# Stick-breaking of the mixed tile between the items of the first slot, through one pipeline with three score buffers

### Which function is being tuned?

```python
def stick_breaking_block(q, k, v, q_pos, k_pos):
    z = jnp.einsum('bhqd,bhkd->bhqk', q, k).astype(jnp.float32) * (SB_DH ** -0.5)
    valid = k_pos[None, :] < q_pos[:, None]
    log_fail = jnp.where(valid, jax.nn.log_sigmoid(-z), 0.0)
    after = lax.cumsum(log_fail, axis=3, reverse=True) - log_fail
    a = jnp.where(valid, jnp.exp(jax.nn.log_sigmoid(z) + after), 0.0)
    return jnp.einsum('bhqk,bhkd->bhqd', a, v.astype(jnp.float32)).astype(v.dtype)
```

### What was edited?

The own block, the four halo pairs and the eight sample blocks become 13 entries, placed one by one ahead of the first 13 items of slot 0. All 45 entries pass through one loop with three pairs of score banks (0, 2 and 5; bank 7 for the mixed outputs): at step m TensorE does the scores of entry m+2, the sums of m and the values of m-1; ScalarE the softplus of m+1 and the weights of m; VectorE the carry of item m and the running sums inside m+1. The halo's buffers hold one head pair each, two of them in turn, so its chain of sums runs once per pair instead of once per two. Two of the three fences go. The queries of slot 0 are loaded ahead of the caches, and the memory tokens and their weights after the last mixed entry. The diff is cut; it goes from the buffers and the order of work to TensorE, ScalarE, VectorE and GpSimd.

```diff
 GAM = [1.0 - 2.0 ** (-5.0 - h) for h in range(4)]
 NM = 96
-RINGS = {"pj": (0, 1), "tp": (2, 3), "sc": (4,), "ro": (6,), "halo": (7,), "z": (0, 2), "o": (4,), "os": (6, 7),
-         "zs": (0, 2, 4), "d": (5, 6, 7), "d3": (5, 6, 7, 0, 1, 2, 3, 4)}
-WIDE = {"sc", "z", "zs"}
+RINGS = {"pj": (0, 1), "tp": (2, 3), "sc": (4,), "ro": (6,), "halo": (7,), "z": (0, 2), "o": (4,), "os": (7,),
+         "z1": (0, 2, 5), "d": (5, 6, 7), "d3": (5, 6, 7, 0, 1, 2, 3, 4)}
+WIDE = {"sc", "z", "z1"}
 HR = 12
 
...
-    sb_o = pb.at
     SPT, ATT, R = ([pb([128, 2, 512], BF16) for _ in range(2)] for _ in range(3))
-    SPH, ATH, RH = (piece(sb_o + 4096 * i, [128, 4, 512], BF16) for i in range(3))
+    pd = Place(d_p)
+    SPH, ATH, RH = ([pd([128, 2, 512], BF16) for _ in range(2)] for _ in range(3))
+    pd = Place(d_h)
+    SPS, ATS, RS = ([pd([128, 2, 512], BF16) for _ in range(2)] for _ in range(3))
     pd = Place(d_n)
     SPO, ATO = pd([128, 512], BF16), pd([128, 512], BF16)
     pd = Place(d_x)
     CK, CV = [pd([128, 2048], BF16) for _ in range(2)], [pd([128, 16, 128], BF16) for _ in range(2)]
...
     PLAN = [("init",), ("unit", 0), ("mproj",)] + [("unit", u) for u in range(1, 9)] + [("mret",)]
-    PLAN += [("sqt", 0), ("halo",), ("sample",), ("sb", 0)]
-    for k in range(len(ITEMS[0])):
-        PLAN += [("u", 0, k), ("v", 0, k)]
-        if k == len(ITEMS[0]) - 3:
+
+    AUX = [("own",)] + [("h", c) for c in range(4)] + [("s", n) for n in range(8)]
+    FIRST = []
+    for i, it in enumerate(ITEMS[0]):
+        FIRST += [AUX[i]] if i < len(AUX) else []
+        FIRST += [("sb", i)]
+    NF = len(FIRST)
+    LAST_AUX = FIRST.index(AUX[-1])
+
+    def at_first(m):
+        return FIRST[m] if 0 <= m < NF else ("none",)
+
+    PLAN += [("sqt", 0)]
+    for m in range(-2, NF + 1):
+        PLAN += [("first", m)]
+        if m == LAST_AUX + 1:
+            PLAN += [("aux_done",)]
+        if m == NF - 2:
             PLAN += [("sqt", 1)]
...
+        def aux_scores(kind, n=0):
...
+        def aux_sums(kind, n=0):
...
+            elif kind == "h":
+                b, x = bank("zh", n), n % 2
+                pe.wait_ge(*after("sp", "h", n))
+                for hp in range(2):
+                    pe.matmul(PS[:, b + hp, :], NEGU8, SPH[x][:, hp, :], start=False, stop=False, skip_group_check=True)
+                pe.wait_ge(*after("rh", n))
+                for hp in range(2):
+                    ins = pe.matmul(PS[:, b + hp, :], NEGO8, RH[x][:, hp, :], start=False, stop=True, skip_group_check=True)
+                ins.then_inc(*full_mark("zh", n))
+            else:
+                c, s, b, x = n // 2, n % 2, bank("zs", n), n % 2
+                pe.wait_ge(*after("sp", "s", n))
+                for hp in range(2):
+                    pe.matmul(PS[:, b + hp, :], NEGU8, SPS[x][:, hp, :], start=False, stop=False, skip_group_check=True)
+                    q0 = hp * 256 + c * 64 + s * 32
+                    pe.matmul(PS[:, b + hp, :], NEGO8[0:64, :], SPO[0:64, q0:q0 + 32].unsqueeze(1).to_broadcast([64, 16, 32]),
+                              start=False, stop=False, skip_group_check=True)
+                pe.wait_ge(*after("rs", n))
+                for hp in range(2):
+                    ins = pe.matmul(PS[:, b + hp, 32:512], NEGO8, RS[x][:, hp, 32:512], start=False, stop=True, skip_group_check=True)
+                ins.then_inc(*full_mark("zs", n))
...
+        def aux_values(kind, n=0):
...
+        def first(m):
+            if m == -2:
+                pe.wait_ge(*after("fence", "b"))
+            kind, *a = at_first(m + 2)
+            if kind == "sb":
+                if a[0] == 0:
+                    pe.wait_ge(*after("sqt", 0))
+                scores(ITEMS[0][a[0]])
+            elif kind != "none":
+                aux_scores(kind, *a)
+            kind, *a = at_first(m)
+            if kind == "sb":
+                sb_sums(0, a[0])
+            elif kind != "none":
+                aux_sums(kind, *a)
+            kind, *a = at_first(m - 1)
+            if kind == "sb":
+                sb_values(0, a[0])
+            elif kind != "none":
+                aux_values(kind, *a)
...
-            b = claim("z", "z", *it["job"])
+            b = claim("z" if it["job"][0] else "z1", "z", *it["job"])
...
-            if k + 2 < len(ITEMS[s]):
+            if s and k + 2 < len(ITEMS[s]):
                 scores(ITEMS[s][k + 2])
...
+        def aux_softplus(kind, n=0):
+            z, sp, _, rows, key, _ = aux_parts(kind, n)
+            exp_of(z, rows, *key)
+            if n >= 2:
+                act.wait_ge(*full("z" + kind, n - 2))
+                act.wait_ge(*after("r" + kind, n - 2))
+            softplus_of(z, sp, rows, *key)
...
+        def first(m):
+            if m == -2:
+                act.wait_ge(*after("fence", "b"))
+                act.wait_ge(*after("consts"))
+            kind, *a = at_first(m + 1)
+            if kind != "none" and m >= 0:
+                act.wait_ge(*sp_of(at_first(m)))
+            if kind == "sb":
+                exp_of(z_of(ITEMS[0][a[0]]), 128, *ITEMS[0][a[0]]["job"])
+                sb_softplus(0, a[0])
+            elif kind != "none":
+                aux_softplus(kind, *a)
+            kind, *a = at_first(m)
+            if kind == "sb":
+                sb_weights(0, a[0])
+            elif kind != "none":
+                aux_weights(kind, *a)
...
+        def aux_sums(kind, n=0):
...
-            for r in range(2):
-                if r:
-                    dve.wait_ge(*full("zh", 1))
-                dve.memset(RH[:, :, :], 0.0).then_inc(*mark("rh_zero", r))
-                dve.wait_ge(*after("rh_zero", r))
-                dve.wait_ge(*after("sp", "h", 2 * r))
-                dve.wait_ge(*after("sp", "h", 2 * r + 1))
+            elif kind == "h":
+                if n >= 2:
+                    dve.wait_ge(*full("zh", n - 2))
+                dve.memset(RH[x], 0.0).then_inc(*mark("rh_zero", n))
+                dve.wait_ge(*after("rh_zero", n))
+                dve.wait_ge(*after("sp", "h", n))
                 for k in range(29, -1, -1):
                     n1 = HN[k + 1]
-                    dst = RH[:, :, HO[k] + HN[k] - n1:HO[k] + HN[k]]
-                    ins = dve.tensor_tensor(out=dst, in0=RH[:, :, HO[k + 1]:HO[k + 1] + n1], in1=SPH[:, :, HO[k + 1]:HO[k + 1] + n1], op=ALU.add)
-                    ins.then_inc(*(mark("rh_step", r, k) if k else mark("rh", r)))
+                    dst = RH[x][:, :, HO[k] + HN[k] - n1:HO[k] + HN[k]]
+                    ins = dve.tensor_tensor(out=dst, in0=RH[x][:, :, HO[k + 1]:HO[k + 1] + n1], in1=SPH[x][:, :, HO[k + 1]:HO[k + 1] + n1], op=ALU.add)
+                    ins.then_inc(*(mark("rh_step", n, k) if k else mark("rh", n)))
                     if k:
-                        dve.wait_ge(*after("rh_step", r, k))
-                for cc in range(2):
-                    c = 2 * r + cc
-                    copy(MIXM[:, 4 + c, 64:96], PS[:, bank("oh", c), 0:32], "oh", c)
+                        dve.wait_ge(*after("rh_step", n, k))
+
+        def aux_out(kind, n=0):
+            if kind == "h":
+                copy(MIXM[:, 4 + n, 64:96], PS[:, bank("oh", n), 0:32], "oh", n)
+            elif kind == "s" and n % 2:
+                copy(MIXM[:, 4 + n // 2, 0:64], PS[:, bank("os", n // 2), 0:64], "os", n // 2)
+
+        def first(m):
+            if m == -2:
+                fence(("b",), ("pe_end", "A"), ("act_end", "A"), ("sret",), ("srets0",), ("srets1",), ("k_out", 7), ("v_out", 7),
+                      ("mixr_out0", 14), ("mixr_out1", 15), ("sq_out", 7))
+                boundary()
+            kind, *a = at_first(m)
+            if kind == "sb":
+                sb_step(0, a[0])
+            kind, *a = at_first(m + 1)
+            if kind in ("h", "s"):
+                aux_sums(kind, *a)
+            kind, *a = at_first(m - 2)
+            if kind in ("h", "s"):
+                aux_out(kind, *a)
+            if m == NF:
+                sb_out(0, ITEMS[0][-1])
...
             if s == 0:
-                pool.wait_ge(*after("fence", "halo"))
-                for n in range(5):
-                    load_cache(n)
+                pool.wait_ge(*after("fence", "b"))
             else:
                 pool.wait_ge(*after("z_full", *ITEMS[s - 1][-1]["job"]))
             pool.dma_start(out=SQT[:, :, :], in_=sqr[s]).then_inc(*dma_mark("sqt", s))
+            if s == 0:
+                for n in range(8):
+                    load_cache(n)
...
-        def sample():
-            for n in range(5, 8):
-                load_cache(n)
-
-        def sb(s):
-            if s:
-                return
-            pool.wait_ge(*after("fence", "sb"))
+        def aux_done():
+            pool.wait_ge(*after("pe_end", "aux"))
+            pool.wait_ge(*after("act_end", "aux"))
```

(158 more changed lines are left out.)

59 lines of the change are left out of this document (16 added, 43 removed).

### What does the profiler show before the change?

How to read it: one execution, slowest core, us unless ns; L and a number is a source line. 1 busy time by engine, 2 the same in 40 slices (tenths; PEclk the granted TensorE clock), 3 DMA queues, 4 the chain that set the end, 5 groups by cost and what they waited for, 6 DMA issues and landing times.

```text
span 2404.9 us, 38513 instructions; the slowest of 8 cores (2387.7 to 2404.9 us)
## 1 busy us (share of the span) xinstructions
PE 1901.0 (79%) x10677; PEld 846.3 (35%) x10677; DVE 1278.6 (53%) x2796; ACT 1458.1 (61%) x2326; POOL 222.3 (9%) x234
## 2 busy tenths in 40 slices
PE   5878888846877788879887878898777888866795
PEld 2444444433323334333332333333234333323342
DVE  2544444443211626665757545655646565565697
ACT  1333333333454678778885768898667898933462
POOL 1000000000100000110101001111100111100131
PEclk9999999965556889889998889999889999978897
DMA  9977779535702231111113302221420212232242
GB/s 174 150 117 124 116 115 130 103 72 83 133 24 49 84 80 66 59 45 71 36 49 128 110 19 88 69 82 49 148 85 32 75 71 71 79 123 88 91 149 86
DMA packets 55931, 211.80 MB, mean 88 GB/s; under 512 B 5696, under 2 KB 22576, under 8 KB 40496
## 3 DMA queue, kind: packets, MB, share of 16 engines
q0 software_dynamic: 20144, 93.71, 21.7%
q1 hardware_dynamic: 35584, 115.64, 14.2%
HBM read 244.16 MB, written 48.11 MB: 122 GB/s over the span
## 4 chain that ended last, share of the span: by engine, by line
PE 47%; ACT 17%; DVE 16%; issue 14%; DMA 4%; DVEq 1%; ACTq 1%; POOL 0%; another core or an unknown queue 0%; SPq 0%; POOLq 0%
PE PS L850 8%; PE PS L484 7%; PE PS L968 5%; ACT ARENA L1129 5%; PE PS L842 4%; ACT ARENA L1125 4%; PE PS L807 3%; PE PS L790 3%; PE PS L811 3%; PE PS L625 2%; PE PS L826 2%; ACT ARENA L1297 2%; ACT ARENA L1217 1%; PE PS L793 1%; ACT ARENA L997 1%
## 5 line engine op out<-in xcount | busy, mean ns | idle before, releaser
L850 PE MATMUL PS<-ARENA 128*128 128x512 bf16 (+1 forms) x2080 | 438.8, 364 | 32.8 <-DVE ARENA L1682 19.6
L1125 ACT ACTIVATE ARENA<-PS 128x1024 f32<-128x1024 f32 (+3 forms) x333 | 299.5, 900 | 153.7 <-PE PS L793 87.6
L1217 ACT ACTIVATE ARENA<-PS 128x1024 bf16<-128x1024 f32 (+3 forms) x320 | 287.3, 898 | 96.0 <-PE PS L811 89.5
L1129 ACT ACTIVATE ARENA<-ARENA 128x1024 bf16<-128x1024 f32 (+3 forms) x333 | 310.3, 932 | 1.6
L484 PE MATMUL PS<-ARENA 128*128 128x512 bf16 (+1 forms) x1064 | 262.3, 396 | 51.9 <-DVE ARENA L1332 21.9
L850 PEld LDWEIGHTS PS<-ARENA 128*128 128x128 bf16 x2080 | 189.9, 102 | 251.3 <-issue 78.5
L1568 DVE TENSOR_TENSOR ARENA<-ARENA 128x1024 bf16<-128x1024 bf16 (+3 forms) x288 | 176.9, 614 | 143.6 <-ACT ARENA L1129 107.1
L790 PE MATMUL PS<-ARENA,KT 64*128 64x512 bf16 (+3 forms) x640 | 167.2, 380 | 96.1 <-ACT ARENA L1217 95.8
L1852 POOL TENSOR_TENSOR ARENA<-ARENA 128x512 f32<-128x512 f32 (+1 forms) x88 | 145.6, 1655 | 724.2 <-DVE ARENA L1707 724.2
L968 PE MATMUL PS<-ARENA 128*128 128x512 bf16 (+1 forms) x748 | 183.0, 395 | 29.4 <-DVE ARENA L1718 29.4
L807 PE MATMUL PS<-ARENA,C 128*128 128x512 bf16 (+3 forms) x640 | 189.0, 381 | 12.6 <-ACT ARENA L1129 12.2
(11 more groups left out here) (189 smaller groups left out, 2257.1 us busy)
## 6 DMA issues: line engine op xcount, KB each, us to landing
ARENA<-w_up SPq DMA_DIRECT2D x40, 1024.0 KB, 4.8
ARENA<-w_dn SPq DMA_DIRECT2D x16, 1024.0 KB, 4.8
ARENA<-lnp POOLq DMA_DIRECT2D x24, 512.0 KB, 5.0
w_up<-w_up POOLq DMA_DIRECT2D x10, 1024.0 KB, 27.5
ARENA<-xu POOLq DMA_DIRECT2D x8, 1024.0 KB, 8.2
ARENA<-xo POOLq DMA_DIRECT2D x16, 512.0 KB, 7.6
ARENA<-w_o SPq DMA_DIRECT2D x8, 1024.0 KB, 6.9
ARENA<-w_q SPq DMA_DIRECT2D x8, 1024.0 KB, 7.7
```

The source lines that it names most:

```text
L850: ins = pe.matmul(PS[:, b, 0:n], wslot(*wkey)[:, kc, fc * 128:(fc + 1) * 128], XT[:, kc, c0:c0 + n], start=kc == 0, stop=kc == 7)
L1125: act.activation(out=EXPZ_of(z, rows), in_=z, func=AF.Exp, scale=0.125).then_inc(*mark("expz", *key))
L1129: act.activation(out=sp, in_=EXPZ_of(z, rows), func=AF.Ln, bias=1.0, scale=1.0).then_inc(*mark("sp", *key))
L1217: act.activation(out=ATT[it["x"]][:, :, it["q0"]:512], in_=z_of(it), func=AF.Exp, scale=0.125).then_inc(*read_mark("z", *it["job"]))
```

### What were the times without the change?

| | us |
|---|---|
| median of 3 runs | 2407.05 (2405.31 to 2514.06) |
| the profiled execution | 2406.48, span 2404.9 (core 2) |
| PE busy | 1901.0 (79%) |
| ACT busy | 1458.1 (61%) |
| DVE busy | 1278.6 (53%) |
| PEclk, 40 slices of 60 us | 9999999965556889889998889999889999978897 |

### What was predicted before the run?

Three limits were seen: halos by VectorE addition chains, samples by TensorE, items by a PE and ACT round trip. The stage was to take 8 + 54 + 78 + 61 = 201 us instead of 225, giving 2383 us, range 2354 to 2402.

### Did it help?

The kernel now needs 0.77% less time.

| | before | after |
|---|---|---|
| median, us | 2428.6 (4 runs, 2405.31 to 2514.06) | 2389.51 (4 runs, 2384.38 to 2495.43) |
| ratio, with its 95% interval | | 0.9923 [0.9909, 0.9937] |
| profiled execution, us | 2406.48, span 2404.9 (core 2) | 2387.8, span 2386.1 (core 5) |
| fence ahead of the mixed tile, us | 523.3 | 525.7 |
| last values of the first slot, us | 748.0 | 729.7 |

What follows compares the result with a forecast made beforehand.

Steps and rivals of the forecast that it cites:

- the start: Beginning of the stage: start, own block and the wait for the queries, taken as about 8 us.
- the items left: End of the stage: 19 items not placed between mixed entries, at 3.2 us instead of 3.78, adding 61 us.
- the pairs: Mixed entries with their items: a halo about 13.5 us, a sample about 9.8 us, together 54 + 78 us.
- items fill the gaps of the mixed entries: In the mixed tile, 13 of the first slot's 32 items go into gaps of 13 entries; about 13 us saved.
- a third buffer takes the scores out of the round trip: In the PE and ACT round trip of first-slot items: scores leave it, 3.2 us an item instead of 3.78.
- The item term: First-slot items after the mixed entries: 3.2 us each instead of 3.78, 61 us for 19 items.
- The two tails: Whole kernel: the less likely outcomes, faster by over 2% (chance 0.17) and slower (chance 0.05).
- the faster case: TensorE: denser work raises its clock from 0.5, and the kernel ends over 2% faster; chance 0.17.
- the slower one: Later-loaded memory weights and four longer halo chains keep PE idle 30 us more, about 2415 us; chance 0.05.

### Why was the prediction nearly right in time and wrong in its reason?

The main cause of the outcome is that the values product of an item no longer stands between the weights of that item and the sums of the next on TensorE. Done alone in the kernel before, with two score buffers and nothing interleaved, that gave a ratio of 0.9933 [0.9915, 0.9951], against 0.9923 [0.9909, 0.9937] for the whole change. A trip from one item's weights to the next fell from 4.52 to 3.94 us in both kernels, and eight items from 30.2 to 25.8 us with the values delayed alone. The stretch from the fence to the last values of the first slot ("the stage") fell from 224.7 to about 208 us by this alone, and to 204.0 with the whole change. With all the rest of the change but the values in their own step the ratio was 0.9995 [0.9983, 1.0008].

- **The size.** The prediction said 2383 us, 24 us saved, in a range of 2354 to 2402. The median was 2389.51 us, and by the ratio of 0.9923 about 18.5 us were saved. The stage was forecast to fall from 225 to 201 us and fell from 224.7 to 204.0. That the sum came so near is in part luck: too little for the start and the items left, too much for the pairs.
- **The step that failed: items fill the gaps of the mixed entries.** The prediction counted it as a gain that an item (3.78 us) disappears beside a halo or a sample; of its 24 us about 13 came from this, the rest from 0.58 us less on each of 19 items. The item does run there, but next to nothing is saved: with the same loop and no items between, the time was the same (0.9922 [0.9902, 0.9942]) and the stage 3.4 us longer. In that kernel the last halo lost about 5 us to a wait for the one bank that all mixed outputs share, so not even the 3.4 us are shown to be filled gaps. Without an item the other halos take 9.6 to 9.9 us instead of 12.8 to 13.1, a sample 6.7 us instead of 9.25, and the items come after at 3.2 us each. The prediction had named the reason itself, that ScalarE reads entries in order and a halo's chain doesn't overlap the next one; it didn't ask what the chains would do without an item between. With items between, two buffers and TensorE's order of before, the kernel was even slower than before, 1.0053 [1.0034, 1.0073].
- **The second step that failed: a third buffer takes the scores out of the round trip.** In the kernel after they still start 0.14 us after the weights, as before, because TensorE does them ahead of the sums and into the banks that those weights have just left. The shorter trip of an item came from the delayed values instead: the kernel before with that delay gave 0.9933 with two buffers and 0.9939 [0.9915, 0.9962] with three. With the sums put ahead of the scores, in the kernel without items between, eight items fell from 25.6 to 21.9 us at the same clock, and the time to 0.9838 [0.9820, 0.9856]. With two buffers, the sums first and the values delayed they took 25.8 us, so it is in this order that the third buffer is of use.
- **The item term, 3.2 us, was right by another way.** It was to come from the third buffer and came from the delayed values. From the last sample's weights to the end 65.7 us passed, 3.28 an item, as 20 items are left after it and not 19; the forecast of 61 us was 4.7 short by that and the tail.
- **The start was mis-sized.** Forecast 8 us, measured 11.0 (525.7 to 536.7). The load of the first slot's queries landed 5.0 us after its issue, TensorE stood 4.4 us before the first item's scores for it, and the first halo's scores come behind them; in the kernel before, a halo's scores began ahead of the fence (522.0 against 523.3 us).
- **The pairs were a little better than forecast.** 12.9 us for a halo with its item (13.5 forecast) and 9.45 us for a sample with its item (9.8). That makes 11.0 + 51.7 + 75.6 + 65.7 = 204.0 us.
- **The two tails.** The granted clock stayed near 0.5 (1.2 GHz) in the changed kernel, so the faster case, a higher clock through denser work, didn't come. Nor did the slower one, TensorE waiting for the memory weights: the first product of the memory stage began 1.55 us after the last values in both kernels, though its weights were loaded later.

What isn't settled: in time, the change and the kernel with delayed values alone differ by less than their intervals. In the stage the change is about 4 us shorter (203.9 to 204.4 us on its eight cores, against 207.6 to 208.8 on cores 0 to 3), in one profiled execution of each; which part of the rearrangement brings these 4 us was not shown.

### What carries over to other kernels?

When two engines hand work back and forth, write down what the in-order engine does between the hand-over it waits for and the work that is waited for; moving a product that nobody waits for behind that work gave here, within the noise of the time, all that a large rearrangement gave, and moving the scores as well gave more. Before counting work as hidden in another stage's gaps, ask whether that stage could overlap with itself instead: here the halo's chains and the samples did, and hiding was worth nothing that showed in the time. Check too what several entries share: one output bank, copied out behind a chain of additions, cost about 5 us as soon as the halos ran one after the other. A deeper buffer helped here only when the order of the instructions used it.

### What did the runs show of the hardware?

TensorE's granted clock averaged 0.50 to 0.55 of full speed in every stretch of the stage, before and after, which is its lower level of 1.2 GHz but for short rises, with PE busy 50 to 88% of these stretches by the profile. It rose to 1.00 (2.4 GHz) and stayed for most of the rest of the stage only in the kernel in which the items' scores came behind the sums, after PE had worked from 640 to 670 us without a gap in the rows; a rise in the changed kernel (0.96 from 623 to 627 us) did not last. The Trainium skill says the same of the direction ("TensorE: Matmul & The Clock Gate", Part 1): the slow clock is the resting state, and activity releases it. How close the gaps must be is not shown: in the kernel before, PE was busy 26.80 of the 27 us from 600 to 627 us, and the clock stayed at 0.50. So a rearrangement that closes the last gaps can pay twice, as it did here, which the expectation for that kernel had not counted.
